# Leaving the constant matmuls out of the tensor engine's program in an attention, convolution and mixture-of-experts trunk

## The diff under test

The helper `keep_awake` and its four calls are left out; two of them stand in the function that runs for both expert phases, so that six places of a run lose them. Nothing that is read anywhere is computed by these matmuls, and no signal hangs on them. All other instructions, and their order on each engine, stay.

```diff
-            def keep_awake(n):
-                for _ in range(n):
-                    pe.matmul(psum[:, 7, 0:T], ones, con[:, 0:T], start=True, stop=True)
...
             def convolution():
-                keep_awake(8)
                 turn_rows(2)
                 all_turned(2, 1)
...
                     mm = pe.matmul(psum[:, VAR_BANK, 0:T], ones, conv["sq"][:, j, :], start=(j == 0), stop=(j == KC - 1))
                 mm.then_inc(C["var"], 1)
-                keep_awake(5)
                 for t in range(NT):
...
                 mm.then_inc(m["logits"], 1)
                 start_from_zero((2, 3))
-                keep_awake(6)
 
                 pe.wait_ge(m["picked"], 1)
...
-                keep_awake(3)
                 pe.wait_ge(m["sel"], 1)
                 for k in range(KC):
                     gather(k)
```

## The program it belongs to

```python
def conformer_conv(h, w_in, b_in, dw_w, dw_b, ln_g, ln_b, w_out, b_out):
    a, g = jnp.split(h @ w_in + b_in, 2, axis=-1)
    u = a * jax.nn.sigmoid(g)
    u = depthwise_causal_conv_31_taps(u, dw_w) + dw_b
    u = jax.nn.silu(layer_norm(u, ln_g, ln_b))
    return u @ w_out + b_out

def hier_moe(h, w_rg, b_rg, w_re, b_re, w_gate, w_up, w_down):
    t = h.reshape(B * S, D)                               # 256 x 1024
    g_p, g_idx = lax.top_k(softmax(t @ w_rg + b_rg), 1)   # one of 4 groups
    e_top, e_idx = lax.top_k(logits_of_that_group, 2)     # two of its 8 experts
    combine = one_hot(ids) weighted by g_p * softmax(e_top)
    for e in range(32):
        hid = jax.nn.silu(t @ w_gate[e]) * (t @ w_up[e])  # 1024 -> 512
        y = y + combine[:, e:e + 1] * (hid @ w_down[e])   # 512 -> 1024
    return y

for i in range(2):
    x = x + (diff_attention, conformer_conv)[i](rms_norm(x))
    x = x + hier_moe(rms_norm(x), ...)
```

## Where the time went without the edit

| what | value |
|---|---|
| median of 3 runs | 1251.62 us (1250.6 to 1253.29) |
| the profiled execution, its own time | 1251.42 us |
| its span | 1249.7 us |
| TensorE busy with matmuls | 1164.4 us, 93% |
| VectorE, ScalarE busy | 299.0 us, 268.0 us |
| constant matmuls (line 369) | 62 records, 379 ns the median one |
| chain that ended last | PE 68%, DMA 26%, VectorE 2%, ScalarE 2% |
| weight stream from 240 to 300 us | 427 GB/s |
| first selection matrix ready (line 1350) | 182.28 us in the first routing, 780.98 us in the second |
| first gather starts (line 651) | 182.39 us and 782.03 us |
| convolution: variance matmuls end, output product starts | 731.47 us, 734.04 us |

### Profiler output for the unedited kernel

How to read it: one execution, slowest core, us unless ns; L and a number is a source line. 1 busy time by engine, 2 the same in 40 slices (tenths; PEclk the granted TensorE clock), 3 DMA queues, 4 the chain that set the end, 5 groups by cost and what they waited for, 6 DMA issues and landing times.

```text
span 1249.7 us, 19188 instructions
## 1 busy us (share of the span) xinstructions
PE 1164.4 (93%) x7910; PEld 652.8 (52%) x7910; DVE 299.0 (24%) x784; ACT 268.0 (21%) x625; POOL 48.0 (4%) x51
## 2 busy tenths in 40 slices
PE   6998889999999989999989999999999998998997
PEld 3445465555555444444448755655555554444443
DVE  3365351111111111111138934311111111111111
ACT  2266421111111111111134552111111111111111
POOL 0000002000000000000004800000000000000000
PEclk9998999999999999999999999999999999999999
DMA  9783115999999999999999133399999999999995
GB/s 335 263 331 146 68 68 207 414 427 428 428 428 429 428 428 428 430 428 428 428 395 390 62 135 135 135 392 426 429 428 428 428 428 428 429 428 428 428 428 212
DMA packets 54296, 436.40 MB, mean 349 GB/s; under 512 B 16241, under 2 KB 16593, under 8 KB 29681
## 3 DMA queue, kind: packets, MB, share of 16 engines
q1 hardware_dynamic: 53584, 435.15, 84.1%
q0 software_dynamic: 672, 0.71, 0.2%
HBM read 434.79 MB, written 1.05 MB: 349 GB/s over the span
## 4 chain that ended last, share of the span: by engine, by line
PE 68%; DMA 26%; DVE 2%; ACT 2%; issue 1%; SPq 0%; DVEq 0%; ACTq 0%
DMA ring<-in_moe_w_up 25%; PE psum L664 25%; PE psum L695 11%; PE psum L706 7%; PE psum L459 6%; PE psum L538 5%; PE psum L479 2%; PE psum L651 2%; PE psum L584 2%; PE psum L674 2%; DMA ring<-in_diff_w_in 1%; PE psum L386 1%; PE psum L613 1%; PE psum L523 1%; PE psum L408 1%
## 5 line engine op out<-in xcount | busy, mean ns | idle before, releaser
L664 PE MATMUL psum<-ring,scratch 128*64 128x256 f32 x4096 | 478.9, 382 | 35.3 <-DMA ring<-in_moe_w_gate 18.0
L664 PEld LDWEIGHTS psum<-ring,scratch 128*64 128x64 f32 x4096 | 288.2, 137 | 211.3 <-issue 66.6
L695 PE MATMUL psum<-ring,h 128*64 128x512 f32 x1024 | 231.5, 594 | 12.2 <-DMA ring<-in_moe_w_down 11.1
L1416 DVE TENSOR_TENSOR scratch<-scratch,psum 128x256 f32<-128x256 f32 x64 | 38.3, 599 | 552.8 <-ACT scratch L1002 552.8
L1013 ACT ACTIVATE h<-psum 64x512 f32<-64x512 f32 x128 | 75.6, 591 | 319.9 <-PE psum L695 318.4
L695 PEld LDWEIGHTS psum<-ring,h 128*64 128x64 f32 x1024 | 73.1, 137 | 134.7 <-issue 127.9
L706 PE MATMUL psum<-h 128*128 128x512 f32 x256 | 118.4, 605 | 2.8 <-ACT h L1013 2.8
L459 PE MATMUL psum<-ring,hT 128*128 128x512 f32 x192 | 85.0, 594 | 1.5 <-DMA ring<-in_diff_w_in 1.5
L1006 ACT ACTIVATE h<-psum 128x256 f32<-128x256 f32 x64 | 24.6, 384 | 255.4 <-PE psum L674 255.4
L706 PEld LDWEIGHTS psum<-h 128*128 128x128 f32 x256 | 46.0, 189 | 61.9 <-issue 61.9
L1002 ACT ACTIVATE scratch<-psum 128x256 f32<-128x256 f32 x64 | 24.5, 383 | 175.5 <-PE psum L664 175.5
(11 more groups left out here) (196 smaller groups left out, 640.8 us busy)
## 6 DMA issues: line engine op xcount, KB each, us to landing
ring<-in_moe_w_gate SPq DMA_DIRECT2D x64, 2048.0 KB, 31.4
ring<-in_moe_w_up SPq DMA_DIRECT2D x64, 2048.0 KB, 34.2
ring<-in_moe_w_down SPq DMA_DIRECT2D x64, 2048.0 KB, 34.7
ring<-in_diff_w_in SPq DMA_DIRECT2D x6, 2048.0 KB, 20.4
ring<-in_conv_w_in SPq DMA_DIRECT2D x4, 2048.0 KB, 30.9
ring<-in_diff_w_out SPq DMA_DIRECT2D x2, 2048.0 KB, 17.8
ring<-in_conv_w_out SPq DMA_DIRECT2D x2, 2048.0 KB, 20.1
x<-in_x SPq DMA_DIRECT2D x2, 512.0 KB, 4.1
```

Of the source, the lines that this page charges most:

```text
L664: mm = pe.matmul(psum[hf * SLOTS:(hf + 1) * SLOTS, bank, col:col + 256], rows_in[:, c, :], w[:, c, hf * 256:(hf + 1) * 256], start=(c == 0 ...
L695: mm = pe.matmul(psum[hf * SLOTS:(hf + 1) * SLOTS, 5, :], moe["hidT"][:, f, :], w[:, f, hf * 512:(hf + 1) * 512], start=(f == 0), stop=(f ...
L1416: V.tensor_tensor(moe["hid"].rearrange("q c k -> q k c"), moe["silu"].rearrange("q (k c) -> q k c", c=FC), psum[:, bank, 256:512].rearrang ...
```

## On the chip

New time over old: 1.0065, so slower.

Without the constant matmuls the kernel takes 1259.24 us, the median of 10 executions (1256.22 to 1265.33), against 1252.12 us for the kernel before beside it (10 executions, 1249.79 to 1255.75): a ratio of 1.0065, 95% interval 1.0041 to 1.0088, so 5 to 11 us slower.

A forecast was written before the change was run, and what follows sets the result against it. Most of the span was taken as bound by TensorE in each expert loop's first half and weight transfers in the second; 6 + 1.5 + 1 - 0.7 - 1.2 = +6.6 us gave 1258.2 us, range 1254.3 to 1264.0 us.

The forecast's parts named there:

- the main term: Ladder and gather of each routing: without fillers the clock falls to its lower level there, costing 6 us in all.
- Ladders and gathers: Both routings: low clock stretches cost about 1.5 us on each ladder and 1.5 us on each gather, 6 us.
- less 0.7 us: Second routing's gather: already partly slow before the change, so 0.7 us is taken off the added cost.
- less 1.2 us that came back: Last fillers ahead of the gather: leaving them out returns about 1.0 us in the second routing, 0.1 to 0.2 in the first.
- The convolution's start: Convolution's transposes and first products: TensorE idles about 5 us before them, and a low clock stretch costs 1.5 us.
- The output product of the convolution: Convolution's output product: TensorE idles 2.5 us before it, and a low clock stretch costs 1 us.
- The strongest other way: All these stretches: clock stays as it is, only the 1.2 us come back, 1250.4 us; chance of within 0.2%: 0.13.

## Afterwards

### Why the time came out as predicted, and which terms did not

The forecast was 1258.2 us, 6.6 us slower, and 1259.24 us was measured, 7.1 us above the median of the kernel before beside it. The mechanism of the main term held: leaving out matmuls that compute nothing makes the ones that remain slower, because TensorE's clock falls to 1.2 GHz at the end of the waits that the 6 fillers ahead of the ladders had filled. What the other groups of fillers are worth can't be seen in the medians.

**The main cause is the 6 constant matmuls ahead of each routing's ladder of small matmuls.** With those alone left out and all others kept, the kernel took 1259.5 us, 1.0050 times the kernel before (1.0031 to 1.0068). With those alone kept, it took 1254.4 us, 1.0004 times (0.9988 to 1.0020). Without them TensorE waits 3.2 us while VectorE picks the experts. At the end of that wait the granted clock falls from 1.00 to 0.50, which is 1.2 GHz; the ladder of small matmuls then starts a pair every 0.43 us in place of 0.22 us, and VectorE, which needs the ladder's sums, is late with the selection: its first selection matrix was ready 4.4 us after the ladder began in the kernel before, and 6.5 us after it in the changed one. In the profiled execution ladder and gather together took 3.4 us longer in the first routing and 1.8 us in the second, 5.2 us in all. The expert loops don't make up for a late start: in the eight kernels' profiles the first loop began anywhere from 184 to 195 us and took 453.8 to 455.3 us to its last combination. Over all executions the granted clock had a median of 0.989 to 0.991 in the kernels with the 6 and of 0.982 to 0.987 in those without them.

It is the work and not the presence of the instructions. With every filler in its place but 32 columns wide in place of 256, the kernel took 1.0062 times the time of before, and the ladder ran at 0.50.

The Trainium skill, page "TensorE: Matmul & The Clock Gate", section "What's actually happening", says that the throttled state is the default and that activity releases it, and lists two states, 1.2 and 2.4 GHz. The traces agree: whole ladders stand at 0.50 or at 1.00, and the values between come from windows that hold a switch.

The terms of the sum, one by one:

- *Ladders and gathers, 1.5 us for each, 6 us in both routings, less 0.7 us because the second gather was slow already, less 1.2 us that came back because 3 fillers stood between ladder and gather: 4.1 us net.* The profiled execution has 5.2 us. The mis-sized term is the ladder's 1.5 us each: the selection came 2.1 us later in both routings, 1.1 us more in all. (The ladder itself grew by 2.9 us, from 3.3 to 6.2 us, so part of that did not reach the selection.) The gathers, put at 2.3 us in all, cost 2.1 us: 5.39 us in place of 4.02 us, and 5.38 us in place of 4.68 us. Of the 1.2 us, 1.0 us came back: the gather had started 0.1 us and 1.05 us after its selection was ready and now follows it within 0.1 us, so that the second gather's start, counted from its ladder's, moved by 1.1 us only. Where the 3 fillers are kept behind a slow ladder they stand in the way for longer: with only the 6 left out the gather started 8.7 and 8.6 us after the ladder began, against 6.5 us without any.
- *The convolution's start, 1.5 us.* From the last combination of the experts to the convolution's first product, the four profiles without its 8 fillers at full width show 14.2 to 14.7 us, three with them 13.1 to 13.2 us, so 1.0 to 1.5 us of direct cost. In one profile with the fillers they began late, ran at the lower clock and made it 17.2 us. In the changed kernel the clock stayed at 0.50 into the first input products as well, and the stretch up to the variance matmuls took 2.5 us longer than before; but over all eight profiles that stretch is 85.3 to 89.3 us with the 8 and 86.3 to 89.4 us without them, so one profile prices nothing here. In medians these fillers are worth nothing that can be seen: with those of the routings kept and those of the convolution left out, the ratio was 0.9995 (0.9975 to 1.0014).
- *The output product of the convolution, 1 us.* It was nothing. With or without the 5 fillers, in all eight profiles, the product started 6.3 us after the variance matmuls began (727.75 to 734.04 us before, 738.00 to 744.28 us after) and took 27.7 us. The wait of 2.56 us there did not bring the clock down, as this window of the kernel after shows:

```profile
738.00:744.00 6.00, 3.72 (x16) 2.95 (x16) 3.47 (x11) 4.50 (x11) 0.00 (x0) 1.00 0.97 410
```

- *The strongest other way, that the clock stays as it is and the time stays within 0.2%.* The interval of the ratio, from 1.0041, excludes it.

So the total was close partly by luck: what the ladders cost beyond their term (1.1 us) and a cost that didn't come (1 us) nearly cancel. The 5.2 us of the routings are also less than the 7.1 us between the medians; where the rest of the medians' difference lies stays open. The 13.3 us between the two profiled executions are not all the change's: 3.0 us arose before the first filler that is left out, 1.4 us at the start and in attention, 1.7 us because the first router's logits fell into a low stretch of the clock (5.35 us against 3.69 us). The same 1.7 us hit the second logits; it did so too in the kernel without only the 3 fillers behind each ladder, whose median is that of before. And 1.35 us arose in the first expert loop, in a low stretch that the kernel before had not.

What stays open: without the 3 fillers behind the ladder the two stretches together were 2.65 us longer in the profile, and the median was 1.1 us lower, interval 2.8 us lower to 0.6 us higher. Part of it was won back in the same profile: a low stretch in the second expert loop, which slows a stretch of gate and up products from 1.95 to 3.6 us in the kernel before, was absent there, and from the first gate product to the end that loop took 461.1 us in place of 462.4 us. So it is in all eight profiles: where the second gather took 6.2 to 6.6 us the loop took 460.6 to 461.1 us, where it took 4.7 to 5.4 us, 462.1 to 462.7 us. Whether this explains the median can't be told from one profile each. The convolution's 8 fillers may likewise hold 1 us that the spread of the executions hides.

### What to carry to other kernels

A wait of TensorE need not be free even where nothing on TensorE is due: what it does to the clock is paid by the next matmuls on the critical path, here a chain of small ones. Try matmuls of a constant in a wait ahead of such a chain, and enough of them: here 2.75 us of such work in a wait of 3.3 us kept the ladder at full speed, and 1.42 us of it did not. Put them where they end before the awaited data comes (the 6 ended 0.6 us ahead of it and cost nothing), and try each group by itself: here one of four carried all of the effect that the medians show. Price a slower chain by when its reader is done, not by its own length: the ladder grew by 2.9 us, and the selection came 2.1 us later.

### What the runs showed of the hardware that wasn't expected

- The 32-column ladder, in which the weight loads are as busy as the matmuls (PEld 6.04 of 6.10 us after), doubles as well at the lower clock: 0.43 us for a pair against 0.22 us. The weight loads slow down with it: those of the fillers took 333 ns in place of 190 ns where the fillers ran slow.
- A ladder of such small matmuls doesn't bring the clock back although TensorE is recorded as busy throughout: 6.10 us busy of 6.10 us, and 0.50 to its end. At the end of a ladder at full speed, with no fillers after it, the clock fell too: the gather took 6.49 us in place of 4.02 us.
- Executions of one and the same changed kernel spread from 1256.2 to 1265.3 us, those of the kernel before from 1249.8 to 1255.8 us. The profiles show part of why: where a low stretch meets the logits, 1.7 us are lost; in other profiles of kernels that are alike up to there it doesn't meet them. The Trainium skill says on the page "TensorE: Matmul & The Clock Gate", section "What's actually happening", that the switch isn't tied to a kernel's start and varies from run to run, and the traces agree: the first router's logits, ahead of which all eight programs are alike, took 5.35 us in four profiles and 3.68 to 3.69 us in the other four.
- In one execution, that of the kernel with only the routings' fillers left out, the convolution's 8 fillers began 3.05 us late with nothing in the profile that they waited for. One 16 KB packet of an instruction queue was moved inside that gap, from 648.2 to 649.3 us. That TensorE waited for its instructions is a guess that no run tested.
